# One clear moved to the dense layer, and expert weights read as 2048-column units in 8 KB pieces

### Which function is being tuned?

```
def dense_swiglu(x, w_gu, w_down):
    h = x @ w_gu
    gate, up = h[..., :D_FF], h[..., D_FF:]
    return (jax.nn.silu(gate) * up) @ w_down

def moe_swiglu(x, w_router, w_gu, w_down):          # top 2 of 8 experts
    logits = (xt @ w_router).astype(jnp.float32)
    top_v, top_i = lax.top_k(logits, TOP_K)
    top_w = jax.nn.softmax(top_v, axis=-1)
    gates = jnp.sum(jax.nn.one_hot(top_i, N_EXPERTS) * top_w[..., None], axis=1)
    for e in range(N_EXPERTS):
        h = xt @ w_gu[e]                             # 1024 x 5632
        y = (jax.nn.silu(h[:, :D_EXPERT]) * h[:, D_EXPERT:]) @ w_down[e]   # 2816 x 1024
        out = out + gates[:, e:e + 1] * y
    return out

x = layer_norm(DEEP_ALPHA * x + mixer(x), ln_g[layer, 0], ln_b[layer, 0])
x = layer_norm(DEEP_ALPHA * x + channel_mixer(x), ln_g[layer, 1], ln_b[layer, 1])
```

### What was edited?

- The clear of `xe` is issued by GpSimd in the dense layer, after its third chunk, ahead of the second layer norm's work.
- Gate and up of the first 2048 columns are no longer two chunks. One unit is 128 rows of 2048 gate columns, the next the same rows' 2048 up columns; all of gate sums in PSUM banks 0 to 2, all of up in 3 to 5. The last 768 columns follow as before, in banks 0 to 2, after the silu has read them. So silu, multiply and transpose run twice an expert (1536 and 576 elements for each partition) and not three times, through one buffer and not two.
- The unit of 2048 columns is one DMA with 8 KB in one piece for each partition; before, it was two DMAs with 4 KB pieces. A down unit is also one DMA, of two neighbouring rows (8 KB). The 768-column units stay two DMAs.
- The first expert reads weight row 128k+p on partition p, not 8p+k, so the matmuls that gather its tokens read 128 consecutive columns of x as their stationary side, not every eighth one.
- In the first expert the wait for the routing (PSUM banks 3 to 5) stands before the second unit, not before the ninth.

```
@@ -64,6 +64,7 @@
     U_MOE = U_O + 4
     WIDTHS = (D, D, FF - 2 * D)
     CHUNKS = len(WIDTHS)
+    WIDE = 2 * D
     GU_E = KD * CHUNKS
     DOWN_FROM = [GU_E, GU_E + KD // 2, GU_E + KD]
     PER_E = GU_E + FC
@@ -174,8 +175,8 @@
 
         xg = sb("xg", [P, GROUPS, 256])
         xgT = sb("xgT", [P, GROUPS, KD, 32])
-        sgE = sb("sgE", [P, 2, GROUPS * 256])
-        actE = sb("actE", [P, 2, GROUPS * 256])
+        sgE = sb("sgE", [P, 2 * GROUPS * 256])
+        actE = sb("actE", [P, 2 * GROUPS * 256])
         hE = sb("hE", [P, CHUNKS, GROUPS * 256])
         ysb = sb("ysb", [P, GROUPS, 256])
         picked = sb("picked", [P, NB, 2, D])
@@ -276,6 +277,7 @@
         q_v = columns(w_q[0], 0, D, 256)
         o_v = w_o[0].rearrange("(u k p) n -> u p k n", p=P, k=2)
         mgu_v = moe_gu[0].rearrange("e (p k) n -> e p k n", k=KD)
+        mgu_first = moe_gu[0][0].rearrange("(k p) n -> p k n", p=P)
         mdown_v = [moe_down[0][:, D * c:D * c + WIDTHS[c], :].rearrange("e (p t) n -> e p t n", p=P) for c in range(CHUNKS)]
         Y_ZERO, LATE_ZERO = (E - 1) * CAP, E * LATE * CAP
         xe = nc.dram_tensor("xe", [E * (1 + LATE) * CAP, D], F32).ap()
@@ -299,8 +301,12 @@
 
         ring_in = [raw_in[(U_MOE + i) % RAW] for i in range(RAW)] + more_in
         trunk_uses = [len(range((U_MOE + i) % RAW, U_MOE, RAW)) for i in range(RAW)] + [0] * (RING - RAW)
-        fast_uses = [len(range(i, FAST, RING)) for i in range(RING)]
-        late_uses = [len(range(i, PER_IT, RING)) for i in range(RING)]
+
+        def parts(l):
+            return 2 if 2 * KD <= l < GU_E else 1
+
+        fast_sum = [sum(16 * parts(m % PER_E) for m in range(i, FAST, RING)) for i in range(RING)]
+        late_sum = [sum(16 * parts(m % PER_E) for m in range(i, PER_IT, RING)) for i in range(RING)]
 
         def ring(n):
             i = n % RING
...
@@ -326,9 +333,11 @@
             n_ = GROUPS * WIDTHS[c] // 4
             return buf[:, 0:n_].rearrange("p (g t b) -> p g t b", g=GROUPS, b=32)
 
-        def gate_up(k, c):
-            flat = ps[:, 3 * (k % 2):3 * (k % 2) + 3, :].rearrange("p b n -> p (b n)")
-            return [flat[:, 768 * i:768 * i + 768].rearrange("p (g n) -> p g n", g=GROUPS)[:, :, 0:WIDTHS[c] // 4] for i in range(2)]
+        def gate_up(narrow):
+            if not narrow:
+                return [ps[:, 3 * i:3 * i + 3, :].rearrange("p b n -> p (b n)").rearrange("p (g n) -> p g n", g=2 * GROUPS) for i in range(2)]
+            flat = ps[:, 0:3, :].rearrange("p b n -> p (b n)")
+            return [flat[:, 768 * i:768 * i + 768].rearrange("p (g n) -> p g n", g=GROUPS)[:, :, 0:WIDTHS[2] // 4] for i in range(2)]
 
 
         def xT_part(buf, s):
@@ -381,15 +390,18 @@
                     sp_.wait_ge(unit_used, done(n - RING))
                 l = n % PER_E
                 dst = ring(n)
-                for half in range(2):
-                    if l < GU_E:
-                        c, t = l // KD, l % KD
-                        d = dst[:, D * half:D * half + WIDTHS[c]]
-                        s = mgu_v[e][:, t, FF * half + D * c:FF * half + D * c + WIDTHS[c]]
+                for half in range(parts(l)):
+                    rows = mgu_first if n < GU_E and it is None else mgu_v[e]
+                    if l < 2 * KD:
+                        d, s = dst, rows[:, l // 2, FF * (l % 2):FF * (l % 2) + WIDE]
+                    elif l < GU_E:
+                        d = dst[:, D * half:D * half + WIDTHS[2]]
+                        s = rows[:, l - 2 * KD, FF * half + WIDE:FF * half + FF]
                     else:
                         c = min((l - GU_E) // 4, CHUNKS - 1)
-                        d = dst[:, D * half:D * half + D]
-                        s = mdown_v[c][e][:, 2 * (l - DOWN_FROM[c]) + half, :]
+                        u = l - DOWN_FROM[c]
+                        d = dst.rearrange("p (t n) -> p t n", t=2)
+                        s = mdown_v[c][e][:, 2 * u:2 * u + 2, :]
                     sp_.dma_start(d, s).then_inc(ring_in[n % RING], 16)
 
             for n in range(FAST):
@@ -542,9 +554,10 @@
                 pool.dma_start(gbT[:, 1, :], ln_b[1, 0].rearrange("(k p) -> p k", p=P)).then_inc(wr_here, 16)
             settle()
             pool.sem_inc(consts, 1)
-            norm(1)
+            pool.wait_ge(ffn_act, 3)
             rows = E * (1 + LATE) * CAP // P
             pool.dma_start(xe.rearrange("(k r) d -> r k d", r=P), zeros.unsqueeze(1).to_broadcast([P, rows, D])).then_inc(xe_clear, 16)
+            norm(1)
 
 
             link(pool.memset(kT2[64:128, :, 0, :], 0.0))
...
@@ -895,11 +908,13 @@
             deviation(2, 1, 2)
             xT_copy(3)
 
-            def taken(c, n, it=None, p=0):
+            def taken(s, narrow, n, it=None, p=0):
                 act.wait_ge(unit_used, done(n, it, p))
-                gate = gate_up(n // PER_E + c, c)[0]
-                act.activation(sgE[:, (n // PER_E + c) % 2, 0:GROUPS * WIDTHS[c] // 4].rearrange("p (g n) -> p g n", g=GROUPS),
-                               gate, ACT.Silu).then_inc(silu_here, 1)
+                if narrow:
+                    act.wait_ge(act_here, 2 * s + 1)
+                gate = gate_up(narrow)[0]
+                g_, n_ = (GROUPS, WIDTHS[2] // 4) if narrow else (2 * GROUPS, 256)
+                act.activation(sgE[:, 0:g_ * n_].rearrange("p (g n) -> p g n", g=g_), gate, ACT.Silu).then_inc(silu_here, 1)
 
             def returned(n, free, counted, rows, it=None, p=0):
                 act.wait_ge(unit_used, done(n, it, p))
@@ -919,12 +934,12 @@
                 if s == 1:
                     act.wait_ge(dispatched, 32 * NB)
                     copy(x[:, :, :], x[:, :, :], scale=ALPHA).then_inc(x_scaled, 1)
-                for c in range(CHUNKS):
-                    taken(c, PER_E * s + KD * c + KD - 1)
-                    if (s, c) == (0, 0):
-                        act.wait_ge(onehT_mm, 1)
-                        copy(onehT[:, :, :, :].rearrange("p b g t -> p (b g t)"),
-                             ps[:, 6:8, :].rearrange("p b n -> p (b n)")[:, 0:NB * GROUPS * P]).then_inc(y_out, 1)
+                taken(s, False, PER_E * s + 2 * KD - 2)
+                if s == 0:
+                    act.wait_ge(onehT_mm, 1)
+                    copy(onehT[:, :, :, :].rearrange("p b g t -> p (b g t)"),
+                         ps[:, 6:8, :].rearrange("p b n -> p (b n)")[:, 0:NB * GROUPS * P]).then_inc(y_out, 1)
+                taken(s, True, PER_E * s + GU_E - 1)
                 if s < E - 1:
                     returned(PER_E * s + PER_E - 1, 64 * s, s + 2, ys_v[s])
             act.wait_ge(y_there, 64 * (E - 1))
...
@@ -1446,24 +1461,29 @@
                 step(dve.tensor_tensor(gpair[:, :, :], pick[:, :, :, E - 1].rearrange("p i b -> p b i"), gw[:, :, 2:4], ALU.mult))
                 link(dve.tensor_reduce(g7[:, :, :], gpair[:, :, :], AX.X, ALU.add))
 
-            def turn_xg(s, q):
+            def turn_xg(s):
                 dve.wait_ge(gathered, 64 * s)
-                spaced = turned_act(0, actE[:, q, :])
-                dve.tensor_copy(spaced.rearrange("p g t b -> p g b t"),
+                dve.wait_ge(h_here, 2 * s)
+                dve.tensor_copy(turned_act(0, actE).rearrange("p g t b -> p g b t"),
                                 xg[:, :, :].rearrange("p g (b t) -> p g b t", t=KD)).then_inc(xg_spaced, 1)
                 dve.wait_ge(xg_spaced, s)
-                dve.transpose(xgT[:, :, :, :].rearrange("p g t r -> p (g t r)"), actE[:, q, :]).then_inc(xg_here, 1)
-
-            def hidden(s, c, n, it=None, p=0):
-                q, n_ = (n // PER_E + c) % 2, GROUPS * WIDTHS[c] // 4
-                up = gate_up(n // PER_E + c, c)[1]
+                dve.transpose(xgT[:, :, :, :].rearrange("p g t r -> p (g t r)"), actE[:, 0:GROUPS * 256]).then_inc(xg_here, 1)
+
+            def hidden(s, narrow, n, it=None, p=0):
+                g_, n_ = (GROUPS, WIDTHS[2] // 4) if narrow else (2 * GROUPS, 256)
+                k = 2 * s + (1 if narrow else 0)
                 dve.wait_ge(unit_used, done(n, it, p))
-                dve.wait_ge(silu_here, CHUNKS * s + c + 1)
-                dve.tensor_tensor(turned_act(c, actE[:, q, :]).rearrange("p g t b -> p g b t"),
-                                  sgE[:, q, 0:n_].rearrange("p (g b t) -> p g b t", g=GROUPS, b=32),
-                                  up.rearrange("p g (b t) -> p g b t", b=32), ALU.mult).then_inc(act_here, 1)
-                dve.wait_ge(act_here, CHUNKS * s + c + 1)
-                dve.transpose(hE[:, c, 0:n_], actE[:, q, 0:n_]).then_inc(h_here, 1)
+                dve.wait_ge(silu_here, k + 1)
+                if narrow:
+                    dve.wait_ge(h_here, k)
+                else:
+                    dve.wait_ge(xg_here, s + 2)
+                dve.tensor_tensor(actE[:, 0:g_ * n_].rearrange("p (g t b) -> p g b t", g=g_, b=32),
+                                  sgE[:, 0:g_ * n_].rearrange("p (g b t) -> p g b t", g=g_, b=32),
```

(68 more changed lines are left out.)

### What does the profiler show before the change?

How to read it: one execution, slowest core, us unless ns; L and a number is a source line. 1 busy time by engine, 2 the same in 40 slices (tenths; PEclk the granted TensorE clock), 3 DMA queues, 4 the chain that set the end, 5 groups by cost and what they waited for, 6 DMA issues and landing times.

```text
span 1241.1 us, 35955 instructions
## 1 busy us (share of the span) xinstructions
PE 1193.5 (96%) x16815; PEld 954.6 (77%) x16815; DVE 417.8 (34%) x553; ACT 296.2 (24%) x490; POOL 98.7 (8%) x141
## 2 busy tenths in 40 slices
PE   8999999999999959999999999999999999999896
PEld 8998997888888857757787886578896585675573
DVE  5976846666645466502002011011010020020032
ACT  5885344455534445200000000000000000000001
POOL 4034201200000200110000000000000000000000
PEclk9999999999999979899999999999999999999998
DMA  9835012755555952699999999999999999999993
GB/s 312 272 136 170 1 35 72 235 182 192 197 180 166 367 197 94 261 390 407 390 404 391 409 404 392 408 391 392 408 390 391 405 395 391 392 405 408 401 396 125
DMA packets 141946, 370.97 MB, mean 299 GB/s; under 512 B 13520, under 2 KB 57280, under 8 KB 141792
## 3 DMA queue, kind: packets, MB, share of 16 engines
q1 hardware_dynamic: 131248, 345.03, 73.7%
q0 software_dynamic: 6256, 20.71, 4.6%
q10 hardware_dynamic: 4288, 2.87, 0.7%
HBM read 353.21 MB, written 15.34 MB: 297 GB/s over the span
## 4 chain that ended last, share of the span: by engine, by line
PE 85%; DMA 8%; DVE 2%; SPq 1%; ACT 1%; issue 1%; POOL 1%; DVEq 0%; POOLq 0%; ACTq 0%
PE ps L1523 83%; DMA over<-in_moe_w_gu 3%; DMA sk<-in_sw_sinks 3%; DMA over<-in_moe_w_down 2%; SPq L393 1%; DMA raw<-in_dn_w_in 1%; ACT ps L641 1%; PE ps L1881 0%; PE ps L1654 0%; DVE lo L968 0%; POOL lnrs L474 0%; DVE x L1020 0%; POOL DT L500 0%; DVE x L1030 0%; DVE x L1495 0%
## 5 line engine op out<-in xcount | busy, mean ns | idle before, releaser
L1462 DVE TENSOR_TENSOR actE<-sgE,ps 128x768 f32<-128x768 f32 (+1 forms) x24 | 34.0, 1415 | 600.7 <-ACT sgE L901 600.7
L1523 PE MATMUL ps<-over,xgT 128*32 128x256 f32 (+1 forms) x4272 | 223.1, 363 | 5.4 <-DMA over<-in_moe_w_gu 3.5
L1523 PE MATMUL ps<-xT_both,hi 128*128 128x256 f32 (+1 forms) x896 | 221.5, 327 | 2.6 <-DVE xT_both L976 2.5
L1523 PE MATMUL ps<-raw,xgT 128*32 128x256 f32 (+1 forms) x4272 | 221.0, 363 | 2.8 <-DMA raw<-in_moe_w_gu 1.2
L1523 PEld LDWEIGHTS ps<-over,xgT 128*32 128x32 f32 x4272 | 166.5, 110 | 56.4 <-issue 9.4
L1523 PEld LDWEIGHTS ps<-raw,xgT 128*32 128x32 f32 x4272 | 161.8, 110 | 57.6 <-issue 3.9
L968 DVE TENSOR_TENSOR lo<-raw,hi 128x2048 fp32r<-128x2048 f32 x62 | 144.4, 2331 | 113.2 <-ACT hi L622 93.2
L1523 PE MATMUL ps<-xT_both,lo 128*128 128x256 f32 x624 | 175.5, 281 | 0.0
L1523 PEld LDWEIGHTS ps<-xT_both,hi 128*128 128x128 f32 x896 | 150.6, 190 | 17.6 <-issue 3.2
L622 ACT ACTIVATE hi<-raw 128x2048 fp32r<-128x2048 f32 x62 | 118.8, 1917 | 115.3 <-PE ps L1523 109.3
L901 ACT ACTIVATE sgE<-ps 128x768 f32<-128x768 f32 (+1 forms) x24 | 18.2, 758 | 438.6 <-PE ps L1523 438.6
(11 more groups left out here) (317 smaller groups left out, 1135.3 us busy)
## 6 DMA issues: line engine op xcount, KB each, us to landing
raw<-in_moe_w_gu SPq DMA_DIRECT2D x118, 512.0 KB, 11.8
over<-in_moe_w_gu SPq DMA_DIRECT2D x118, 512.0 KB, 12.7
raw<-in_moe_w_down SPq DMA_DIRECT2D x86, 512.0 KB, 10.4
over<-in_moe_w_down SPq DMA_DIRECT2D x76, 512.0 KB, 10.6
raw<-in_moe_w_gu SPq DMA_DIRECT2D x60, 384.0 KB, 11.1
over<-in_moe_w_gu SPq DMA_DIRECT2D x60, 384.0 KB, 9.5
raw<-in_ffn_w_gu SPq DMA_DIRECT2D x44, 512.0 KB, 4.5
raw<-in_dn_w_in SPq DMA_DIRECT2D x32, 512.0 KB, 8.6
```

Source lines behind the costliest of these rows:

```text
L1462: dve.tensor_tensor(turned_act(c, actE[:, q, :]).rearrange("p g t b -> p g b t"), sgE[:, q, 0:n_].rearrange("p (g b t) -> p g b t", g=GROU ...
L1523: return pe.matmul(dst, lhsT, rhs, start=start, stop=stop)
```

### How long did it take before?

| what | value |
|---|---|
| time, median of 3 | 1244.56 us (1244.37 to 1245.19) |
| the profiled execution: its time, its span | 1242.81 us, 1241.1 us |
| PE busy | 1193.5 us (96%) |
| DVE, ACT, POOL busy | 417.8, 296.2, 98.7 us |
| chain that ended last | PE 85%, DMA 8%, DVE 2% |
| DMA queue q1: packets, MB | 131248, 345.03 |
| packets under 8 KB | 141792 of 141946 |

### Did it help?

The kernel now needs 2.6% less time.

The changed kernel takes 1213.07 us, median of 4 runs (1211.24 to 1214.64), against 1244.88 us for the kernel before (4 runs beside it): ratio 0.9739, interval [0.9718, 0.976], 31.8 us less.

A forecast was written before the change was run, and what follows sets the result against it. Attention was held by the sinks' load queued behind the clear, the expert stage by TensorE and DMA at nearly the same pace. 1244.6 - 13.5 - 9 - 2.5 = 1219.6 us; predicted 1219.5 us, range 1209 to 1233.

The forecast's parts named there:

- The wait for the sinks goes, worth 13.5 us: Attention: moving the 9 MB clear to the dense layer ends TensorE's 13.4 us wait for scores, counted as 13.5 us.
- The clear costs the dense layer little, a microsecond or so: Dense layer: the moved clear shares DMA engines with the weight loads and may cost a microsecond or so.
- Late experts wait for weights, and larger pieces remove 9 of 10 us: Last three experts: TensorE loses about 10 us waiting for weights; 8 KB pieces and half as many DMAs save 9.
- The gather with consecutive columns saves 2.5 us: First expert's gather, 7.91 us in 32 strided matmul records: consecutive columns save 2 to 3 us, counted as 2.5.
- Silu, multiply and transpose still fit: Expert stage: these steps fit under the next units in the new order too; no time counted.
- The way to the other side: Expert stage, bound by DMA throughout: larger pieces lower the DMA rate by 4%, giving back over 25 us, some 1250 us.

### Why was the prediction right in the main and fell 6 us short of the gain?

The kernel became 31.8 us faster for two main causes: the load of the attention sinks no longer stands in a queue behind a 9 MB clear (15.4 us less in attention; the clear moved alone took the kernel before to 1227.7 us), and expert weights in 8 KB pieces ended nearly all of TensorE's waits for weights in the late experts (10.1 us; with 4 KB pieces put back the kernel took 1223.8 us). Consecutive columns in the first expert's gather gave the rest, 4 to 7 us (with the stride put back the kernel took 1217.7 us). By the medians of these three runs the parts are worth 17.5, 10.7 and 4.6 us, 32.8 us together. The forecast was 1219.5 us in a range of 1209 to 1233, and the time was 1213.1 us.

**The wait for the sinks goes, worth 13.5 us.** Right in its mechanism, 2 us low. The 8 KB took 35.4 us to land before and 3.2 us after. The prediction took TensorE's wait of 13.4 us for the whole of the gain; the stretch from the end of the dense layer to the routing's prefix sums shortened by 15.4 us. The clock gives the difference: in the trace before, the granted clock stood at 0.50 from 439.0 to 452.6 us, within the wait and behind it, and the 16 matmuls right behind the wait took 4.07 us, after the change 2.22 us at a clock of 1.00. That is 1.9 us beside the 13.4. The wait was one of order in the queue: with the clear left in attention but the sinks issued ahead of it, the clear took 43 us beside the projection weights and the kernel 1213.8 us, as fast as the changed one. A wait of this kind is seen by setting the size of a load against its time to landing, since 8 KB don't need 35 us.

**The clear costs the dense layer little, a microsecond or so.** Right, and even that microsecond was not there. The layer ends 0.6 us later in the profiled run, with 289 and 382 GB/s moved in two slices that held 182 and 192 before, but TensorE is already those 0.6 us behind at 21 us from the start, long ahead of the clear. In two other profiled runs with the clear there (the clear moved alone, the stride put back) the layer took 2.3 and 2.4 us longer; TensorE was already falling behind at 234 us, before the clear was issued at 256 to 258 us, and went on so after the clear had landed. What slowed it there is open.

**Late experts wait for weights, and larger pieces remove 9 of 10 us.** The mechanism was right and the sum close, 10.1 us, in part by luck: no row showed an 8 KB piece, so the sign itself was a guess until the runs, and some 2 of the 10 us were put in the last group of the eighth expert, behind whose mark the tail took 15.9 us before and 16.0 us after. Of the 10.1 us, 9.2 fell in the last three experts and 0.9 in the four ahead of them. The waits for weight DMAs themselves fell from 5.7 to 0.7 us; short idle times without a named releaser (4.8 to 2.4 us) and 3.4 us at a clock of 0.50 in the last expert, shortly behind the longest wait, give most of the rest.

4 KB pieces put back cost 10.7 us, while one DMA instead of two with the pieces left at 4 KB took 1244.7 us, ratio 1.0005 [0.9993, 1.0018] to the kernel before. Size, not number. The margin is thin on both sides. An expert moves 34.6 MB of weights (3 x 1024 x 2816 x 4 bytes) and 0.8 MB of rows; at TensorE's pace of 86.5 us that is 409 GB/s, and the kernel before moved 399 GB/s from 600 to 1200 us. The ring of 13 buffers pays for the difference through five experts; then TensorE is short, at 88 and 92 us an expert. What the pieces raised can be read from the queue's line on the page (packets, MB, share of 16 engines' span), for the kernel before, the changed kernel, and the kernel before with one DMA a unit:

```profile
q1 hardware_dynamic: 131248, 345.03, 73.7%
```

```profile
q1 hardware_dynamic: 100144, 345.01, 74.0%
```

```profile
q1 hardware_dynamic: 126768, 345.01, 73.4%
```

345 MB in 73.7% of 16 engines' 1241.1 us are 23.6 GB/s an engine before, and 74.0% of 1209.5 us give 24.1 GB/s after, 2.2% more. The kernel before with one DMA a unit stood at 73.4% of 1243.4 us, again 23.6 GB/s. Two per cent of rate were enough for nearly all of the loss because 2.5% was all that lacked, and the ring covers a small rest (the changed kernel moved 405 GB/s from 600 to 1160 us).

The single packets in the traces say why the larger piece is quicker. From 600 to 1100 us a piece of 4 KB is one packet of 160 ns in the median, a piece of 8 KB one of 311 ns, one of 3 KB takes 122 ns and one of 4 bytes 9 ns. All four fit an estimate of 9 ns a packet and 0.037 ns a byte, so one packet for two saves 9 ns of 320. An expert has 27 units of 128 such pieces; 9 ns for each, over 16 engines, are an estimated 1.9 us of 86.5, or 2.2%.

The page "DMA: Bandwidth & Descriptors" of the Trainium skill, Specifications, puts the minimum transfer for line rate at 512 B. By that row alone pieces of 4 KB and 8 KB would run alike, and the traces disagree: 23.6 and 24.1 GB/s. The section "Why small descriptors are slow (HBM only)" of the same page of the Trainium skill gives each packet a fixed overhead of about 3 cycles beside one for every 32 bytes, and each DMA operation 32 bytes of descriptor metadata. By the first, one piece of 8 KB would be an estimated 1.2% quicker than two of 4 KB (262 cycles against 259), by the second an estimated 0.4% (32/4096 less 32/8192). The direction is right; the 2.9% of the packets (320 against 311 ns) is nearly twice the two together.

**The gather with consecutive columns saves 2.5 us.** The mechanism was right, the size wrong, and this is the step that left the forecast furthest off: 4.3 of the 6.4 us. The prediction priced the instructions alone, and low: the gather went from 7.91 to 3.78 us, a weight load from 335 to 192 ns. It left out the clock. In the trace before, the clock fell to 0.50 some 2 us into the gather and stayed there for the first 3.5 us of the first expert, and the first expert took 89.7 us; after, the clock was 1.00 throughout and it took 87.0 us. That is another 2.7 us which stood in no term. The clock doesn't account for all of it: 3.5 us at half pace are an estimated 1.7 us, and with 4 KB pieces put back into the changed kernel, at a clock of 1.00, the first expert took 87.5 us, so 0.5 us belongs to the fetching. With the strided gather alone put back, the low clock (0.50 from 499.7 to 513.3 us) and the longer first expert (90.3 us) came back, and the kernel took 1217.7 us.

The Trainium skill, page "SBUF — State Buffer", in its section "Door 1: The DMA port swizzle", says that SBUF has 16-byte cachelines and that fp32 can be strided for free only up to four elements' reach. A stride of eight fp32 is past that, and the trace agrees: 335 ns a load against 192, the same at a clock of 1.00 and of 0.50.

**Silu, multiply and transpose still fit.** Right: no wait of TensorE for them has a row after, and with 4 KB pieces back the seven late experts took 614.7 us in the new order, exactly as before. The larger unit by itself is neutral; its use is to make a piece of 8 KB possible.

**The way to the other side** (larger pieces lower the rate by 4%, 1250 us) did not come. A fetch with 8 KB pieces can be far slower, though, for another reason: split in two DMAs of 64 partitions it took 1605.3 us.

### What carries over to other kernels?

Set each small load's size against its time to landing: one that takes many times as long as its like (35.4 us for 8 KB here, where loads of 4 KB on the same queue took 2.4 to 6.6 us) may stand behind a bulk transfer in its queue, and moving either in the order frees it, even if both still run at the same time. Where TensorE and the loads are within a few per cent of each other, the size of a weight piece for each partition is worth a trial, and whether it helps shows in the last experts, when the ring has run empty, not in the mean. Read the stationary operand (the side of a matmul that is loaded into TensorE ahead of it) in consecutive columns where the layout of the weights lets the rows be named freely. And look at the granted clock behind any wait or slow stretch of TensorE: here the low clock's cost lay in the work that followed, 1.9 us behind the wait in attention and an estimated 1.7 us behind the gather.

### What did the runs show of the hardware?

- Two DMAs of 64 partitions each, 8 KB for each partition, moved 256 GB/s with the DMA share at 1.02; one DMA of 128 partitions with the same pieces, 405 GB/s from 600 to 1160 us at TensorE's pace. From 600 to 1100 us a packet of 8 KB took 558 ns in the median in the first case and 311 ns in the second. The Trainium skill ("SBUF — State Buffer", section "Can I just issue two DMAs to hit both halves?") says that such a pair serializes. The traces agree: the same bytes in one DMA were 1.6 times as fast.
- Pieces of 8 KB gave 2.2% more rate an engine than pieces of 4 KB (24.1 against 23.6 GB/s). The packets' median times, 9 ns for 4 bytes, 122 for 3 KB, 160 for 4 KB and 311 for 8 KB, fit an estimated 9 ns a packet and 0.037 ns a byte.
- Strided weight loads (128x128 fp32, every eighth column) took 334 to 338 ns and consecutive ones 192 ns; the strided time was the same at a granted clock of 1.00 and of 0.50.
- In three traces with these strided loads (the kernel before, the clear moved alone, the stride put back) the clock fell to 0.50 in the gather, 1.8, 6.1 and 0.7 us after its start, and was back at 1.00 between 4 and 7 us after its end, though TensorE counts as busy in the gather. In the fourth (one DMA a unit) it stood at 0.50 for 3.4 us from 0.7 us ahead of the gather and again from 6.1 us after its start. In three traces with consecutive loads (the changed kernel, 4 KB pieces put back, sinks ahead of the clear) it stayed at 1.00. The kernel with two DMAs of 64 partitions has consecutive loads too, and there it stood at 0.50 for 3.4 us from 0.8 us ahead of the gather, which took 4.95 us and not 3.78. So the stride goes with the low clock in all four traces, but is not the only thing that does.
- SyncE's wait for free buffers rose from 118.1 to 394.7 us when two DMAs a unit became one, at unchanged time: it is no measure of spare bandwidth.
